# Two semaphores for the sample's cached keys and values, an earlier own weight block, and a moved sum of squares in a hybrid decoder layer

**Profiler page.** How to read it: one execution, slowest core, us unless ns; L and a number is a source line. 1 busy time by engine, 2 the same in 40 slices (tenths; PEclk the granted TensorE clock), 3 DMA queues, 4 the chain that set the end, 5 groups by cost and what they waited for, 6 DMA issues and landing times.

```text
span 430.0 us, 8945 instructions; the slowest of 8 cores (425.5 to 430.0 us)
## 1 busy us (share of the span) xinstructions
PE 416.9 (97%) x3738; PEld 388.0 (90%) x3738; DVE 185.0 (43%) x484; ACT 154.1 (36%) x354; POOL 36.9 (9%) x55
## 2 busy tenths in 40 slices
PE   6999998999999999999999999999999999999993
PEld 6899997999997686778988999999999999999993
DVE  3995688344425366449666424312111100101263
ACT  4666554454524432465556430131111110101042
POOL 1021161000003130000000000020000000000111
PEclk9899998999999999999999999999999999999998
DMA  7992055242136836965233299999999999996001
GB/s 206 330 282 87 2 159 136 60 126 75 54 102 202 287 108 136 255 195 149 99 99 106 93 309 319 327 342 327 322 335 344 338 310 335 349 335 228 2 2 50
DMA packets 27104, 85.16 MB, mean 198 GB/s; under 512 B 3944, under 2 KB 7788, under 8 KB 26616
## 3 DMA queue, kind: packets, MB, share of 16 engines
q1 hardware_dynamic: 26392, 83.14, 61.9%
q0 software_dynamic: 384, 1.18, 0.9%
q10 hardware_dynamic: 288, 0.27, 0.2%
HBM read 82.42 MB, written 5.43 MB: 204 GB/s over the span
## 4 chain that ended last, share of the span: by engine, by line
PE 87%; DMA 7%; DVE 3%; SPq 1%; issue 0%; ACT 0%; POOLq 0%; DVEq 0%
PE bank L667 27%; PE bank L972 20%; PE bank L995 13%; PE bank L949 7%; PE bank L654 4%; PE bank L960 3%; PE bank L849 3%; PE bank L881 3%; DMA win_v<-win_v 3%; DMA w_lat<-w_lat 2%; DMA w<-w_first 2%; PE bank L1002 1%; PE bank L860 1%; DVE w_lo L1256 1%; PE bank L715 1%; PE bank L818 1%
## 5 line engine op out<-in xcount | busy, mean ns | idle before, releaser
L972 PE MATMUL bank<-xg,ring 128*128 128x132 f32 x576 | 65.5, 276 | 0.0
L972 PEld LDWEIGHTS bank<-xg,ring 128*128 128x128 f32 x576 | 65.1, 190 | 0.0
L995 PE MATMUL bank<-act,ring 128*128 128x132 f32 x512 | 57.8, 276 | 0.0
L995 PEld LDWEIGHTS bank<-act,ring 128*128 128x128 f32 x512 | 57.7, 190 | 0.0
L667 PE MATMUL bank<-w_hi,x_hi 128*128 128x256 f32 (+1 forms) x224 | 41.9, 290 | 0.0
L667 PE MATMUL bank<-w_lo,x_hi 128*128 128x256 f32 (+1 forms) x224 | 40.4, 283 | 0.0
L667 PE MATMUL bank<-w_hi,x_lo 128*128 128x256 f32 (+1 forms) x224 | 40.2, 281 | 0.0
L667 PEld LDWEIGHTS bank<-w_hi,x_hi 128*128 128x128 f32 x224 | 33.4, 195 | 0.5 <-issue 0.2
L1160 ACT ACTIVATE x_sq<-x_own 128x132 f32<-128x132 f32 x16 | 5.0, 313 | 79.4 <-DVE x_own L1591 53.4
L667 PEld LDWEIGHTS bank<-w_lo,x_hi 128*128 128x128 f32 x224 | 33.1, 193 | 0.0
L667 PEld LDWEIGHTS bank<-w_hi,x_lo 128*128 128x128 f32 x224 | 32.8, 190 | 0.0
(11 more groups left out here) (324 smaller groups left out, 637.9 us busy)
## 6 DMA issues: line engine op xcount, KB each, us to landing
ring<-w_up SPq DMA_DIRECT2D x32, 512.0 KB, 19.1
ring<-w_down SPq DMA_DIRECT2D x32, 512.0 KB, 19.1
ring<-w_gate SPq DMA_DIRECT2D x16, 512.0 KB, 4.3
x<-xt SPq DMA_DIRECT2D x8, 512.0 KB, 11.6
w<-w_first SPq DMA_DIRECT2D x16, 256.0 KB, 8.5
ring<-w_merge SPq DMA_DIRECT2D x8, 512.0 KB, 10.3
ring<-w_out SPq DMA_DIRECT2D x8, 512.0 KB, 16.6
ring<-w_ple_gate SPq DMA_DIRECT2D x8, 512.0 KB, 15.7
```

Source lines behind the costliest of these rows:

```text
L972: last = pe.matmul(out[:, :TOK], w[:, k, :], x[:, k, :], start=k == 0, stop=k == KD - 1)
L995: last = pe.matmul(out[:, :TOK], w[:, k, :], m.act[:, f, :], start=f == 0, stop=f == N_UP - 1)
```

**Starting point.**

- time, median of 3 runs: 432.09 us
- the profiled execution's own time: 432.01 us
- span of its slowest core: 430.0 us
- spans of cores 0, 3, 5, 6: 430.0, 429.5, 430.0, 429.4 us
- spans of cores 1, 2, 4, 7: 426.4, 426.3, 426.3, 425.5 us
- granted TensorE clock, mean by core 0 to 7: 0.982, 0.990, 0.996, 0.989, 0.988, 0.988, 0.982, 0.993
- TensorE busy: 416.9 us, 97% of the span
- VectorE, ScalarE, GpSimd busy: 185.0, 154.1, 36.9 us

**Task.**

```python
h = rms_norm(x, g_mix)
qa, ka, va, cq, ckv, kpe, ga, gb = split(h @ w_in)     # one input projection
# branch A: dilated windows; the sample also reads its cached keys and values
k_ext = concatenate([cache_win_k, ka]); v_ext = concatenate([cache_win_v, va])
o_a = combine([dilated_attn(qa, k_ext, v_ext, w, d) for w, d in ((128,1),(512,4),(2048,16))])
# branch B: latent attention on rms_norm(ckv) and rope(kpe), queries from rms_norm(cq) @ w_uq
o_b = mla(...)
x = x + (sigmoid(ga) * (o_a @ w_oa) + sigmoid(gb) * (o_b @ w_ob)) @ w_o
x = x + square(relu(rms_norm(x, g_ffn) @ w_up)) @ w_down
x = x + sigmoid(rms_norm(x, g_ple) @ w_ple_gate) * (p_emb @ w_ple)
y = rms_norm(x, g_final)
```

**Modification.** The load of the cached values (win_v) signals a semaphore of its own, win_v_in, for which win_value waits; win_score waits for the load of the cached keys alone. In the list of weight blocks that SyncE sends after the latent jobs, ("own", 1) stands ahead of ("kv", 2), each with the wait that it had. VectorE sums the squares of tile 0 after the first quarter (2 of 8) of the low latent weights, and no longer after all of them.

```diff
         self.rope_spread = sem("rope_spread")
+        self.win_v_in = sem("win_v_in")
...
-    for read, n in (("kv", 2), ("own", 1), ("own", 2), ("kv", 3), ("own", 3)):
+    for read, n in (("own", 1), ("kv", 2), ("own", 2), ("kv", 3), ("own", 3)):
         sp.wait_ge(g.full, filled(*last_job(read, n - (2 if read == "kv" else 1))))
         load_block(read, n)
...
-            sp.dma_start(m.win_v[:, :, :], io["win_v"]).then_inc(g.win_in, 16)
+            sp.dma_start(m.win_v[:, :, :], io["win_v"]).then_inc(g.win_v_in, 16)
...
-            pe.wait_ge(g.win_in, 32)
+            pe.wait_ge(g.win_in, 16)
...
         elif kind == "win_value":
             wait_taken("win_turn", 0)
+            pe.wait_ge(g.win_v_in, 16)
             pe.wait_ge(g.moved, 16)
...
     for k in range(KD):
+        if k == KD // QUARTERS:
+            sum_squares(0)
         dve.wait_ge(g.lat_hi, k + 1)
         dve.scalar_tensor_tensor(m.w_lat_lo[:, k, :], m.w_lat[:, k, :], m.gains[:, 0, k:k + 1], m.w_lat_hi[:, k, :].bitcast(F32),
                                  ALU.mult, ALU.subtract).then_inc(g.lat_lo, 1)
-    sum_squares(0)
     take_high(1)
```

**Forecast.** TensorE, 97% busy, sets the end; core 5 would fall 430.0 - 3.3 - 1.0 = 425.7 us, but the slowest core ends near 426.3 us, so 432.1 - 3.7 = 428.4 us, range 426.7 to 430.6 us.

**After the run.** The edit saved 0.63% of the run time.

The changed kernel takes 429.65 us (median of 39 runs), the kernel before 432.17 us in the same comparison: ratio 0.9937, 95% interval 0.9922 to 0.9951. That is 2.5 us less; 3.7 us less was forecast.

What follows compares the result with a forecast made beforehand.

Steps and rivals of the forecast that it cites:

- the floor under the slowest core: Span of the slowest core: the four fast cores barely move, so the slowest ends near 426.3 us, 3.7 us less.
- Some 3.3 us return on the late cores with own block 1: TensorE around own block 1, 69 to 76 us: 1.56 us of idle and about 1.7 us of clock, nearly all returned.
- 1.0 us for the cached values on core 5: Sample's scores start without waiting for the values: 1.0 us on core 5, nothing where the values land in time.
- The squares count as 0, give or take 0.7 us: Tile 0's squares moved among the low weights: about 1 us TensorE wait there, 0.21 us sum wait gone; net 0.
- The four fast cores barely move, and the slowest ends near 426.3 us: Cores 1, 2, 4 and 7, at 425.5 to 426.4 us, barely move; the slowest ends near 426.3 us, 3.7 us off.
- the 0.2 us that the block was to give to cores that kept their clock: Own block 1 sent earlier: 0.2 us expected back on the cores other than the slow ones.
- The way to a slower kernel: New stall in the first matmuls keeps the clock down longer, 3 us more at half clock: about 433.5 us; slower 0.03.

**Why the prediction was partly right: the direction and the mechanism held, the floor under the slowest core did not.**

The kernel got faster, 429.65 us against 432.17 us, a ratio of 0.9937 (0.9922 to 0.9951); 428.4 us with a range of 426.7 to 430.6 us had been forecast.

**The main cause.** TensorE is busy for 97% of the span, so what counts is what it waits for. The largest part of the gain is own weight block 1 arriving before TensorE asks for it. With the swap of the two blocks alone, the mean span of the eight cores fell from 428.12 to 427.08 us, by 1.04 us of the 1.89 us that the whole change takes off the mean (427.96 to 426.07 us). The semaphore of the cached values alone gave 0.49 us, the earlier squares alone 0.29 us, which is only 1.5 times its standard error. The three add up to 1.82 us. The stages agree: from the first sample projection to the query up-projection, where the block is waited for, a core took 75.0 us on average over the 24 profiled cores that had the old order and 73.8 us over the 40 with the new one, and the separate semaphore took 0.5 us off the stretch behind (12.5 to 12.1 us). The time of the slowest core alone does not rank the parts, since its intervals overlap (0.9935 to 0.9989 with the swap alone, 0.9915 to 0.9976 with the semaphore alone).

**"Some 3.3 us return on the late cores with own block 1": right for a late core.** Between 69 and 76 us core 5 of before is busy for 5.25 us at a granted clock of 0.76, in the changed kernel for 6.63 us at 1.00. Its query up-projection starts 3.0 us earlier, at 130.5 instead of 133.5 us, of which 0.2 us had been gained at the start. Over all profiles the stretch around the block took 76.9 us on cores of the old order that lost the clock, against 73.7 us on cores of the new order that kept it. But such a core is a matter of chance, not of its number, and the profile of before, with four of eight, had more of them than most: two other kernels in the old order had 1 in 16. With the swap alone core 0 still waited 2.8 us for the block at a clock of 0.76, and spanned 431.6 us.

**"1.0 us for the cached values on core 5": right in kind, small on average.** The wait is gone on all cores. Before it was there on three of eight (1.0, 0.8 and 0.4 us), and a core without it had nothing to gain: on the mean of the cores the sample's scores gain 0.3 us beyond the 1.8 us gained ahead of them.

**"The squares count as 0, give or take 0.7 us": right.** TensorE on core 5 waits 0.7 us for the low latent weight behind the squares, where about 1 us had been expected, and no longer for the sum. Tile 1's split begins 2.0 us sooner (at 12.28 instead of 14.29 us): 1.4 us of it are the squares, which used to stand between 12.90 and 14.29 us, and the rest came from weights that arrived earlier in that execution. Alone, the move took 0.29 us off the mean span; its effect on the time (0.9984, 0.9949 to 1.0019) cannot be told from none.

**"The four fast cores barely move, and the slowest ends near 426.3 us": this step failed.** It treated the fast half as a floor to which the late half would sink, and so made 3.7 us of it. What the runs showed is a shift of all: the early tenth of the cores moved from 425.9 to 424.2 us, the middle from 427.9 to 426.0 us, the late tenth from 429.8 to 427.9 us (427.5 us in a larger set of executions). The term mis-sized is the 0.2 us that the block was to give to cores that kept their clock: these took 74.5 us for the stretch around it in the old order and 73.7 us in the new one, 0.8 us less. With the 0.5 us of the semaphore that is 1.3 of the 1.7 us by which the early tenth moved. The spread between the early and the late tenth, 3.9 us, did not close, and was still 3.3 to 3.7 us. Other delays strike a core here and there in any execution, and the time is that of whichever is struck hardest.

One such delay stood between 146 and 156 us. In the profile of the changed kernel core 1 led at 140 us, 2.7 us ahead of its own place before, and was the slowest at the end with 428.3 us: VectorE and ScalarE were released 3 us late and together, TensorE waited 1.65 and 1.69 us for them, and the stretch from the sample's scores to the first score took 21.9 us instead of 17.0 us. On the mean of the eight cores this gave back 0.9 of the 2.1 us gained until then, against a profile of before in which no such delay happened to fall. The 1.89 us by which the mean span fell have all such delays in them, before and after. With GpSimd's gathers of the cached latents held back by some 12 us, that stretch took 17 us on all eight cores of one execution and the slowest spanned 426.5 us, near the floor that had been forecast. That does not show the gathers to be the cause: two of the seven profiles with the gathers in their old place have no core that waits 0.9 us or more there, and over all its executions the kernel took 429.4 us against 430.4 us for the whole change beside it, with intervals that overlap.

**The way to a slower kernel** (a longer stall of the first matmuls at half clock, 433.5 us) did not come: with the squares alone moved the kernel was not measurably slower.

What stays open: what releases these two engines late, and whether the change makes it more frequent. Such releases held TensorE up on no core in the one profile of before and on four and three of eight in the two of the changed kernel. But they come with one part of the change alone: with only the squares moved three of eight cores waited 0.8 to 1.7 us at the sample's values, with only the two blocks swapped one waited 1.7 us. ScalarE was released late by a "remote" event on one core of before too (after 4.5 us, at no cost to TensorE), and eight cores of one execution are few.

**What to carry to other kernels.**

When a kernel runs on eight cores, a wait seen on the slowest of them in one profile is one draw. Read it on all cores, and of more than one execution where possible, take the sum for the mean core, and let the slowest core fall by about that much: here 1.9 us on the mean, 1.7 and 2.5 us on the slowest in two comparisons, where the gap between late and early cores had promised 3.7 us. Send first what the next job needs, even when what stands ahead of it in the list could be sent sooner, and let each load that has a reader of its own signal by itself. The Trainium skill, "DMA: Bandwidth & Descriptors", section "Why a DMA increments its semaphore by 16 and not by 1", asks for one semaphore per transfer in flight, for the sake of the data; no run here shows wrong data from a shared one, but this case shows that a shared count also costs time, up to 1.9 us on one core.

**What the runs showed of the hardware that was not expected.**

TensorE's clock fell to half behind the wait for own block 1, though not always. Over the eight profiles of this case, 14 cores waited 1.0 us or more for that block, and 6 of them show a granted clock of 0.76 to 0.79 between 69 and 76 us, of the two levels 1.0 (2.4 GHz) and 0.5 (1.2 GHz); of the 50 that waited less, none does. On core 5 of the kernel before the clock still read 1.00 from 69 to 71 us, while TensorE was busy for only 0.66 of these 2 us, and 0.50 from 72 to 75 us, when it was busy again:

```profile
core 5: us, PE busy (x) PEld busy (x) DVE busy (x) ACT busy (x) POOL busy (x), PEclk, DMA share, GB/s
...
69.00:70.00 1.00, 0.36 (x4) 0.16 (x2) 0.97 (x5) 0.00 (x0) 0.00 (x0) 1.00 0.80 305
70.00:71.00 1.00, 0.30 (x16) 0.24 (x16) 0.93 (x8) 0.41 (x2) 0.00 (x0) 1.00 0.54 206
...
72.00:73.00 1.00, 0.90 (x29) 0.48 (x18) 0.04 (x1) 1.00 (x4) 0.00 (x0) 0.50 0.07 16
73.00:74.00 1.00, 1.00 (x5) 1.00 (x6) 1.00 (x3) 1.00 (x4) 0.00 (x0) 0.50 0.00 0
```

With only the semaphore of the values apart, one execution has both cases, core 6 with 2.2 us of waits and core 7 with 1.5 us:

```profile
core 6: us, PE busy (x) PEld busy (x) DVE busy (x) ACT busy (x) POOL busy (x), PEclk, DMA share, GB/s
69.00:76.00 7.00, 5.40 (x84) 4.81 (x85) 4.75 (x19) 6.04 (x16) 0.00 (x0) 0.76 0.11 40
...
core 7: us, PE busy (x) PEld busy (x) DVE busy (x) ACT busy (x) POOL busy (x), PEclk, DMA share, GB/s
69.00:76.00 7.00, 5.41 (x98) 4.62 (x97) 5.41 (x23) 5.03 (x14) 0.00 (x0) 1.00 0.27 95
```

TensorE is busy for the same time in this window, so its busy time alone does not tell which core loses the clock. From the first sample projection to the query up-projection core 6 took 77.4 us and core 7 75.3 us. Of these 2.1 us, 0.7 us are the longer waits, which leaves about 1.4 us for the clock. The Trainium skill, "TensorE: Matmul & The Clock Gate", section "HAM oscillation — how this bites in real kernels", describes waits for DMA after which the next matmuls run cold. The traces agree in that only cores with such waits, 1.0 us or more in all, lost the clock; 8 of the 14 kept it.

VectorE and ScalarE can be released about 3 us after TensorE has finished the product that they wait for, both at once, while TensorE itself goes on (core 1 of the changed kernel). In the profile such a wait ended "<-remote", and one of TensorE's own waits behind it read "<-issue". It was seen between 146 and 157 us, during GpSimd's gathers by indirect DMA or up to 4 us after the last of them was issued (on core 1 the last was issued at 146.88 us, the release came at 150.35 us). With later gathers no core of eight waited 0.9 us or more behind it. The same holds for two of the seven profiles with the gathers in their old place, so the cause stays open.
